# Attention heads by pairs, an earlier bias table, and the samples' state outputs as wide products

## The diff under test

Six things are changed. (1) The samples' outputs are four products for eight heads' states: the queries stand masked in `qm` (32 columns for each pair of heads, the rest zero), the states are the moving operand 512 columns wide, VectorE keeps the sample's own block of each row (`turn`) and sums, and a small product with the identity turns the rows back (`sT`). (2) The passes over the DeltaNet state that feed `su` are split: `i2 * v` goes to GpSimd, `sgs * bk` and the difference stand ahead of the last state step on VectorE. (3) Piece 5 of `ev_in_b` is also cut in high and low parts. (4) MoBA's heads run two by two. (5) The product of `bx`, its copy and its store stand in the first feed-forward block, and its load back is issued at once after the norm of the odd layer. (6) The turn and output matrices of S5 go from step 4 to step 7 of the attention, and table scratch moves to other places.

```diff
-B_SPLIT = 6
+B_SPLIT = 5
...
+        chf = ch[:, :, :].rearrange("p a b -> p (a b)")
+        picked = chf[:, 0:HD]
+        qm = chf[:, HD:HD + 32 * HC].rearrange("p (c j) -> p c j", c=HC)
+        turns = tmp[:, :, :].rearrange("p a b -> p (a b)")[:, 0:NS * HD].rearrange("p (s v) -> p s v", s=NS)
...
+            pool.wait_ge(xt_wide, 4)
+            nc.gpsimd.tensor_tensor(ws2, cst("i2", 64).unsqueeze(1).unsqueeze(1).broadcast_to([128, HC, NS, HD]),
+                                    vb[:, :, L:T].unsqueeze(3).broadcast_to([128, HC, NS, HD]),
+                                    ALU.mult).then_inc(ws2_ready, 1)
...
+                if l == 0:
+                    drained(pool, ("bx",))
+                    pool.dma_start(A["bias_x"], bxs).then_inc(bx_stored, 16)
...
-            def attend(name, n, hd, after=None):
-                for i in range(n + 2):
-                    if i < n:
+            def attend_pairs(name, n, hd, after):
+                for j in range(n // 2):
+                    pair = (2 * j, 2 * j + 1)
+                    for i in pair:
                         head_exp(name, i)
-                    if 0 <= i - 1 < n:
-                        head_turned(name, i - 1)
-                    if 0 <= i - 2 < n:
-                        head_out(name, i - 2, hd)
-                    if after:
-                        after(i)
+                    after(2 * j)
+                    if j:
+                        for i in pair:
+                            head_out(name, i - 2, hd)
+                    after(2 * j + 1)
+                    for i in pair:
+                        head_turned(name, i)
...
+            bx = A["bias_x"]
+            act.wait_ge(bx_stored, 16)
+            act.dma_start(hank, bass.AP(tensor=bx.tensor, offset=bx.offset,
+                                        ap=[[1, 128], [512, H], [1, 384]])).then_inc(bias_in, 16)
...
-                if i == 4:
+                if i == 7:
                     for q in range(2):
...
+            def attend_pairs(name, n, q, k, vt, between):
+                for j in range(n // 2):
+                    scores_of_pair(name, j, q, k)
+                    between(2 * j)
+                    if j:
+                        values_of_pair(name, j - 1, vt)
+                    between(2 * j + 1)
+                    head_turn(name, 2 * j)
+                    head_turn(name, 2 * j + 1)
+                between(n)
+                values_of_pair(name, n // 2 - 1, vt)
+
+            def scores_of_pair(name, j, q, k):
+
+                b = [open_(("S", name, 2 * j + p)) for p in range(2)]
+                for qt in range(2):
+                    for p in range(2):
+                        ps = slice(64 * p, 64 * p + 64)
+                        ins = mm(b[p][:, qt * L:(qt + 1) * L], q[ps, j, qt * 128:(qt + 1) * 128], k[ps, j, 0:L])
...
+            def values_of_pair(name, j, vt):
...
+                for kt in range(2):
+                    for p in range(2):
+                        hh_ = 2 * j + p
+                        ins = mm(b[p][64 * p:64 * p + 64, 0:L], vt[:, kt, hh_ * 64:(hh_ + 1) * 64],
+                                 ptb[:, p, kt * L:(kt + 1) * L], kt == 0, kt == 1)
...
-            def state_out(name, st, q, n):
-                pe.wait_ge(sst_ready, 4 * n)
+            def state_out(name, st, n):
+
                 b = begin(("sO", name))
+                pe.wait_ge(qm_ready, n)
                 for c in range(HC):
-                    for s in range(NS):
-                        for p in range(2):
-                            ps = slice(64 * p, 64 * p + 64)
-                            ins = mm(b[ps, c * NS + s:c * NS + s + 1], st[ps, c, s, :], q[ps, c, L + s:L + s + 1])
+                    ins = mm(b[32 * c:32 * c + 32, :], qm[:, c, :], st[:, c].rearrange("p s v -> p (s v)"))
                 end(ins)
+            def state_rows(name, n):
+
+                b = begin(("sT", name))
+                pe.wait_ge(picked_ready, n)
+                for p in range(2):
+                    ins = mm(b[64 * p:64 * p + 64, 0:128], picked, ident)
+                return b, ins
...
-            def attend(name, n, hd, scale, after):
+            def attend_pairs(name, n, hd, scale, after):
                 scores, normalise = head_steps(name, hd, scale)
-                for i in range(n + 1):
-                    if i < n:
+                for j in range(n // 2):
+                    pair = (2 * j, 2 * j + 1)
+                    for i in pair:
                         scores(i)
-                    if i >= 1:
-                        normalise(i - 1)
-                    after(i)
+                    for i in pair:
+                        normalise(i)
+                    for i in pair:
+                        after(i)
...
+            dve.wait_ge(sgs_in, 16)
+            tt(wsd, sgs, bc4(bk[:, :, L:T]), ALU.mult).then_inc(w_ready, 1)
+            dve.wait_ge(w_ready, 1)
+            dve.wait_ge(ws2_ready, 1)
+            tt(ws2, ws2, wsd, ALU.subtract).then_inc(w_ready, 1)
+            full(dve, ("WL", G4[3]))
+            for k in range(KC):
+                dve.wait_ge(hb_high, k + 1)
+                tt(hb_lo[:, k, :], h[:, k, :], hb_hi[:, k, :].bitcast(F32), ALU.subtract).then_inc(hb_low, 1)
+            pieces_low("ev_in_b", 5)
             full(dve, ("S", "gdn", 1))
...
-            dve.wait_ge(sgs_in, 16)
-            tt(ws1, sgs, bc4(bk[:, :, L:T]), ALU.mult).then_inc(w_ready, 1)
-            dve.wait_ge(w_ready, 1)
-            step(tt(ws2, cst("i2", 64).unsqueeze(1).unsqueeze(1).broadcast_to([128, HC, NS, HD]),
-                    bc4(vb[:, :, L:T]), ALU.mult))
-            tt(ws2, ws2, ws1, ALU.subtract).then_inc(w_ready, 1)
...
+            def pick_states(name):
+
+                key = ("sO", name)
+                full(dve, key)
+                drain(tt(turns, bank(key)[:, :].rearrange("p (s v) -> p s v", s=NS),
+                         cst("turn", NS).unsqueeze(2).broadcast_to([128, NS, HD]), ALU.mult), key)
+                drained(dve, key)
+                V.tensor_reduce(picked, turns.rearrange("p s v -> p v s"), AX, ALU.add).then_inc(picked_ready, 1)
```

More of the change, by code:

```diff
@@ L164, in memory, with attend_pairs @@
         lin(f"wo{l}", KC, 4, 2048)
-    def attend(name, n, between):
-        for i in range(n + 2):
-            if i < n:
-                order.append(("S", name, i))
-            between(i, 0)
-            if 0 <= i - 1 < n:
-                order.append(("PT", name, i - 1))
-            between(i, 1)
-            if 0 <= i - 2 < n:
-                order.append(("O", name, i - 2))
+    def attend_pairs(name, n, between):
+        for j in range(n // 2):
+            pair = (2 * j, 2 * j + 1)
+            order.extend([("S", name, i) for i in pair])
+            between(2 * j)
+            if j:
+                order.extend([("O", name, i - 2) for i in pair])
+            between(2 * j + 1)
+            order.extend([("PT", name, i) for i in pair])
+        between(n)
+        order.extend([("O", name, i) for i in (n - 2, n - 1)])
     def ffn(l):
-        lin(f"gu{l}", 2 * FT, 2, 2048, after=lambda m: m or order.append(("ss", "ffn", l)))
+        lin(f"gu{l}", 2 * FT, 2, 2048,
+            after=lambda m: m or order.extend([("ss", "ffn", l)] + [("bx",)] * (l == 0)))
         lin(f"down{l}", KC, 1, SLOTW)
@@ L225, in make_plan @@
         order.append(("kv", k))
+    order.append(("sT", "hgrn"))
     for g in G4:
@@ L247, in inputs @@
         if m == 2:
-            order.extend([("bx",), ("bs", 0), ("bs", 1)])
+            order.extend([("bs", 0), ("bs", 1)])
         if 2 <= m < 10:
@@ L254, in make_plan, with pages @@
     order.extend([("vt", 0), ("vt", 1)])
-    def pages(i, part):
-        if part:
-            return
+    def pages(i):
         if i == 0:
             order.append(("self",))
-        if i == 4:
+        if i == 7:
             order.extend([("s5ab", 0), ("s5ab", 1), ("s5k",)])
@@ L279, in value_pages @@
             order.append(("so", "moba", i // 2))
-    attend("moba", H, pages)
+    attend_pairs("moba", H, pages)
     for i in range(NT // 2):
@@ L497, in build @@
         ws2, e = place(e, HC, NS, HD)
+        wsd, _ = place(e, HC, NS, HD)
         dt_, e = place(e, 4, 512)
@@ L583, in build @@
         hank, e = place(e, H, 384)
+        ovt_at = e
         ovt, e = place(e, 2, 512)
@@ L590, in build @@
         spt = [place(e + 512 * k, 4, 4, 32)[0] for k in range(4)]
+        ssc_at = e
         ssc, e = place(e, 2, 1024)
@@ L916, in samples_out @@
                 drain(f(dst[:, i // 2, :], bank(key)[:, :], ACT.Copy), key)
-            def attend(name, n, hd, after=None):
-                for i in range(n + 2):
-                    if i < n:
+            def attend_pairs(name, n, hd, after):
+                for j in range(n // 2):
+                    pair = (2 * j, 2 * j + 1)
+                    for i in pair:
                         head_exp(name, i)
-                    if 0 <= i - 1 < n:
```

(107 more changed lines are left out.)

43 lines of the change are left out of this document (13 added, 30 removed).

## What the kernel has to compute

```python
# one token of a sample, DeltaNet and HGRN2; S is (64 x 64) per head and sample
S_gdn = exp(g) * S0 + k (beta * (v - exp(g) * S0^T k))^T ;  o_gdn = S_gdn^T q
S_hg  = diag(f) * S0 + (1 - f) v^T                       ;  o_hg  = S_hg^T q
# MoBA, prompt: 256 queries and keys, one block
s = q k^T * hd**-0.5 + bias_t[head, rel_bucket(qpos - kpos)]
p = softmax(where(qpos >= kpos, s, -inf)) ;  o = p v
```

## The kernel as it stood

| what | before |
|---|---|
| median of three runs | 1061.75 us (1061.21 to 1063.65) |
| the profiled execution, its span | 1063.81 us, 1062.0 us |
| TensorE busy, its instructions | 1005.8 us (95%), 8612 |
| VectorE busy | 711.4 us (67%) |
| ScalarE busy | 429.7 us (40%) |
| mean granted TensorE clock | 0.961 |
| chain that ended last: TensorE, issue, VectorE | 73%, 9%, 9% |
| HBM traffic | 191 MB, 180 GB/s over the span |

### One profiled run, no edit

One profiled execution on the slowest core, in us unless ns is written; L12 is line 12 of the kernel. 1 busy time (PEld: TensorE's weight loads), 2 busy tenths in 40 slices (PEclk: granted clock), 3 DMA queues, 4 the chain that ended last, 5 costly groups with the idle time before them and its releaser, 6 DMA issues.

```text
span 1062.0 us, 21451 instructions
## 1 busy us (share of the span) xinstructions
PE 1005.8 (95%) x8612; PEld 891.3 (84%) x8612; DVE 711.4 (67%) x1519; ACT 429.7 (40%) x812; POOL 103.4 (10%) x204
## 2 busy tenths in 40 slices
PE   7997998999999999999999888898999999999996
PEld 5876986988897999999997564467899799999996
DVE  6865628763865789896647575478275578999552
ACT  3443225534664543445322102432266454444320
POOL 0010002311010012121000000000100001212100
PEclk9988999978999999999999997879999999999999
DMA  8331023521495454555444898855845445455531
GB/s 347 124 120 41 4 86 119 193 88 62 150 393 195 166 182 177 189 198 202 173 144 160 306 323 269 313 159 200 349 171 180 179 165 193 168 196 195 211 119 42
DMA packets 41573, 192.49 MB, mean 181 GB/s; under 512 B 4602, under 2 KB 5754, under 8 KB 24578
## 3 DMA queue, kind: packets, MB, share of 16 engines
q1 hardware_dynamic: 35858, 165.30, 44.4%
q0 software_dynamic: 4576, 24.25, 6.0%
q10 hardware_dynamic: 1040, 1.57, 0.4%
HBM read 183.74 MB, written 7.35 MB: 180 GB/s over the span
## 4 chain that ended last, share of the span: by engine, by line
PE 73%; issue 9%; DVE 9%; ACT 3%; SPq 2%; DMA 2%; POOL 0%; DVEq 0%; ACTq 0%; POOLq 0%
PE bank L1358 72%; DVE work L2080 3%; DMA ring<-in_pool_k 2%; PE bank L1361 2%; SPq L679 1%; DVE work L2083 1%; ACT work L838 1%; DVE ring_r L2080 1%; SPq L652 1%; ACT work_r L838 1%; DMA x<-in_x 1%; DVE work L2955 1%; DVE tmp L2083 0%; DVE sq L2080 0%; DVE mix_r L2080 0%
## 5 line engine op out<-in xcount | busy, mean ns | idle before, releaser
L1358 PE MATMUL bank<-h_r,ring_r 128*128 128x264 f32 (+1 forms) x896 | 237.7, 286 | 0.3 <-DVE ring_r L2080 0.3
L838 ACT ACTIVATE work_r<-ring 128x2048 fp32r<-128x2048 f32 (+1 forms) x60 | 125.1, 2089 | 191.0 <-PE bank L1358 191.0
L1358 PE MATMUL bank<-h_r,work_r 128*128 128x264 f32 x704 | 200.8, 285 | 0.0
L1358 PE MATMUL bank<-sq_r,work_r 128*128 128x264 f32 x704 | 199.9, 284 | 0.0
L2080 DVE TENSOR_TENSOR ring_r<-ring,work_r 128x2048 fp32r<-128x2048 f32 (+1 forms) x60 | 150.2, 2506 | 46.9 <-ACT work_r L838 46.9
L1358 PE MATMUL bank<-h,ring 128*128 128x264 f32 x736 | 175.2, 395 | 3.4 <-DMA ring<-in_od_in 3.4
L1358 PEld LDWEIGHTS bank<-h,ring 128*128 128x128 f32 x736 | 141.8, 194 | 31.0 <-issue 6.1
L1358 PEld LDWEIGHTS bank<-h_r,ring_r 128*128 128x128 f32 x896 | 162.5, 188 | 0.9 <-issue 0.6
L1358 PE MATMUL bank<-work_r,ring_r 128*128 128x264 f32 (+1 forms) x480 | 135.8, 283 | 0.0
L1358 PEld LDWEIGHTS bank<-sq_r,work_r 128*128 128x128 f32 x704 | 132.5, 188 | 0.1
L1358 PE MATMUL bank<-work_r 128*128 128x264 f32 x704 | 129.7, 285 | 3.0 <-DVE ring_r L2080 2.9
(11 more groups left out here) (277 smaller groups left out, 1328.0 us busy)
## 6 DMA issues: line engine op xcount, KB each, us to landing
ring<-in_gu SPq DMA_DIRECT2D x44, 1024.0 KB, 4.9
ring<-in_down SPq DMA_DIRECT2D x16, 1408.0 KB, 6.2
ring<-in_pool_k SPq DMA_DIRECT2D x64, 256.0 KB, 3.7
ring<-in_pool_v SPq DMA_DIRECT2D x64, 256.0 KB, 4.0
ring<-in_ev_in_a SPq DMA_DIRECT2D x8, 1024.0 KB, 6.6
ring<-in_ev_in_b SPq DMA_DIRECT2D x8, 1024.0 KB, 4.8
work<-in_cv POOLq DMA_DIRECT2D x8, 1024.0 KB, 18.1
ring<-in_od_in SPq DMA_DIRECT2D x8, 1024.0 KB, 5.7
```

The lines of the kernel that those rows point to most:

```text
L838: return nc.scalar.activation(out, in_, func, **k)
L1358: return nc.tensor.matmul(out, lhsT, rhs, start=start, stop=stop, skip_group_check=True)
```

## A guess before measuring

Where the change acts TensorE was taken as nearly always busy, slowed by waits on VectorE and a sagging granted clock. 1061.75 - 8 - 7 - 2 = 1044.8 us; predicted 1045 us, 1036 to 1055 us, 8 times in 10.

## Timing with the edit

The kernel now needs 1.6% less time.

The new kernel took 1045.03 us (median of four runs, 1044.34 to 1047.55) against 1061.67 us before (1061.21 to 1063.65): a ratio of 0.984, 95% interval 0.9821 to 0.9858.

What follows compares the result with a forecast made beforehand.

Steps and rivals of the forecast that it cites:

- 8 for the even layer: Even layer: state-update wait and work, samples' outputs and one more split piece together 11.6 us, of which 8 us were kept.
- 7 for the pairs of heads: MoBA stage: heads two by two gain 8.5 us, of which 7 us were kept.
- 2 for the early bias table: Page-load stretch: the 1.57 MB bias load leaves it, 4.8 us of transfer, of which 2 us were kept.
- 8.5 us of products side by side: MoBA stage: one head's values and the next one's scores run together, 1.06 us for each of eight heads.
- waits on softmax: MoBA stage: waits, 2.52 us at 689.23, become fewer but longer, as two heads are normalised before two turns.
- 4.8 us of transfer: Page-load stretch: time of the 1.57 MB bias load, where page loads run at 326 GB/s.
- The ring's slots: Page-load stretch: the slots also limit, so only 2 of 4.8 us were kept.
- I keep 8 us: Even layer: 11.6 us cut to 8, as narrow products cover a ScalarE and VectorE chain and VectorE gets new passes.
- the new passes of VectorE: Even layer: masking and summing add about 3 us to VectorE.
- The way to the slower side: MoBA: two softmax latencies idle TensorE four times, some 5 us each; even layer's gain lost; 1066 us; chance of slower 0.06.

## Review

### Why the prediction was right

The forecast was 1045 us, a gain of 17 us in three terms: 8 for the even layer, 7 for the pairs of heads, 2 for the early bias table. The measured gain is 16.6 us, with about 4, 10 and 4 us. The total was right since the errors cancelled, and that was luck; in the largest term the mechanism, too, was only partly the one that the forecast named.

*The main cause.* The heads two by two are the largest part. The eight heads took 71.7 us before and 61.9 after; with the heads one by one again and S5's turn and output matrices back in their old place, and all else new, they took 72.1 us and the kernel 1055.2 us instead of 1045.0. The forecast had 8.5 us of products side by side and kept 7, as it feared waits on softmax. The overlap itself came: the scores and values of the eight heads take 8.8 us of TensorE instead of 21.0 with the heads one by one, part of it at half clock. But it is not what most of the time hangs on. With the pairs' order kept, and one whole-array product between the two heads so that they can't run together, the kernel took 1046.7 us: 8.5 us of the 10 are there without the overlap, by the medians, and 1.7 us, within the scatter, come with it. By the stretch, of one execution each, it is more even: 66.7 us, so 5.4 from the order and 4.8 from running side by side, of which up to 3.3 us are the added products themselves. The two measures don't agree on the shares; what both show is that the order, together with the move of the S5 matrices, neither of which the forecast gave a gain, is worth at least as much as the overlap, to which it gave 7 us. It removes idle time, 11.2 to 6.0 us of TensorE at the same busy time. The forecast expected "fewer but longer" waits on softmax; in the new kernel they are fewer and not longer, some 7 us in four waits on VectorE and ScalarE instead of 10 us in six, the longest 2.4 instead of 2.5 us. That page products now stand between two heads' softmax passes is the likely reason, read from the order and not tested. The share of the S5 matrices is open.

*The early bias table.* The forecast said 4.8 us of transfer leave the stretch of the page loads, and kept 2. The stretch up to the first scores fell from 48.0 to 44.0 us, and with the table late again it was 49.5 us, the kernel 1052.0. The reason held, the discount didn't: the load took 16.8 us to land between the page loads, and TensorE waited for weights (2.84 us before, 0.88 after) and pages (1.79 and 1.02 before, 0.61 and 0.21 after). The ring's slots limited less than was feared.

*The even layer.* Nearly every product came out as forecast. The wait of 3.16 us ahead of the state update is gone, the update takes 3.60 us instead of 5.40 at full clock, the samples' outputs 1.06 us each instead of 3.98 and 3.90: about 11.5 us with the cut piece. What failed is the step "I keep 8 us". With the narrow products, the state passes in their old place and the uncut piece put back, and all else new, the kernel took 1049.2 us, so the edits are worth about 4 us by the medians. By the stretch from the DeltaNet's level products, at 100 us, to the memory attention, at 300, they are worth 4.4 us against the kernel before, and 6.7 against the one with the edits taken back. Two waits on VectorE took most of the rest: TensorE now waits 3.90 and 4.30 us where it waited 0.54 and 1.64, and the products that turn the rows back take 0.4 to 0.7 us each. Even so, counted from the level products, TensorE is through the second wait 7.1 us earlier than before; behind that point 2.7 us are given back where TensorE is busy all the time, at a granted clock of 0.85 over 82.0 us instead of 0.87 over 79.3. By these two figures some 25 us of that part run at the lower level, 1.2 GHz, instead of 21: an estimated 4 us more, which cost about 2 us, a term that the forecast did not have.

For the first wait the forecast had counted the new passes of VectorE as 3 us of its own work. The two copies of 64 x 32 take 4.60 us, as each ends with a pass of GpSimd (197.70 and 200.01 us, the copies' end 200.04); moved behind GpSimd's passes they take 0.36 us. But then the subtractions beside those passes took 4.98 us instead of 2.50, so the whole is a hold-up of VectorE by GpSimd, not the cost of the copies; moving them gained 1.2 us in that stretch, and the kernel took 1041.0 us. Before the change the same subtractions already took 5.05 us beside the same passes; TensorE waited only 0.54 us for them then. The Trainium skill, "SBUF — State Buffer", section "SBUF: two separate sides", says that VectorE and GpSimd share one port pair under an exclusive lock: an instruction of VectorE that needs the pair, and one of GpSimd, block each other for the whole of the one that started first. The copies' and passes' common ends agree with that rule.

Of the second wait no run takes anything away. By the trace VectorE multiplies the masked states at 217.62 us, right behind the last of the DeltaNet's gated norms, and TensorE goes on when that is done. One of the norm's passes takes 2.50 us there beside a pass of GpSimd of 3.63 us, and its three sisters 0.49 us each: about 2 us of the wait are a hold-up of the same kind, by the trace alone.

*What no experiment separates.* The first 100 us were 1.5 us shorter in the new kernel's profile, and the 105 us behind the heads 3.3 us longer, both at another granted clock. In the first 100 us the kernel with the even layer as before was just as early (99.7 against 100.2 us). Behind the heads two other kernels with heads side by side took 105.2 us, as before the change, and two took 106.1 and 109.8, so the pairs don't force the longer time; that it is chance alone isn't shown.

*The way to the slower side*, two softmax latencies in the open with the clock at half, didn't come: TensorE idled 15.3 of 61.9 us, 2.4 us more than before, but the granted clock was 0.86 instead of 0.81.

### What to carry to other kernels

When narrow products become wide ones, look at what they covered: here 5.8 us were taken off TensorE, and the chain on VectorE that had run beneath them came out as waits. Two heads of 64 in pairs saved at least as much by their order as by running side by side, and the overlap turns into waits on pages when the loads don't keep up (3.1 us of them apart, 9.2 side by side). A large load that needs no late input pays by leaving the stretch in which the ring is full: 2.9 to 5.5 us for 4.8 us of estimated transfer. And a sum that comes out right says little about its terms: take the edits back one by one.

### What the runs showed of the hardware

- Products on the two halves of the array overlap without being written in turns: with all four records of one head ahead of the other's, the two heads' scores took 1.14 us, their starts 14 ns apart; with one product of 8 columns on the whole array between them, 1.13 us each. The Trainium skill, "TensorEngine Tiling (Array Packing)", section "Key Properties", says that different tiles can run in parallel, which agrees.
- A copy of 64 x 32 elements on VectorE, 0.18 us when alone, took 2.30 us beside a pass of GpSimd.
- TensorE's granted clock is 0.50, the 1.2 GHz level, while HGRN2's small products keep it busy without a gap, just after its wait of 4.30 us. The windows of the new kernel:

```profile
210.00:218.50 8.50, 3.93 (x42) 2.81 (x34) 5.58 (x9) 5.75 (x11) 4.59 (x2) 0.85 0.72 241
218.50:228.00 9.50, 9.50 (x170) 8.22 (x170) 8.67 (x18) 0.00 (x0) 0.00 (x0) 0.50 0.01 3
228.00:238.00 10.00, 10.00 (x126) 7.44 (x124) 1.38 (x6) 1.18 (x2) 0.00 (x0) 0.50 0.00 1
```

- The same code behind the heads took 71.04 us at a clock of 1.00 and 72.72 at 0.98, in executions of two kernels that differ only ahead of it. On this kernel of one core, differences under some 3 us can't be read from medians alone, and from a stretch of one execution only where other kernels with the same code agree on it.
